# Attention's output product, residual, modulation and the second layer's routing in one block, by tiles of 128 tokens

## The diff under test

The output product, its norm and the residual leave the attention block; `modulate` and `route` go. A new block `out_and_route` does all of it tile by tile: while TensorE multiplies tile 1, tile 0 is normed, added, modulated and turned; while tile 1 is modulated and turned, tile 0's groups and experts are chosen and its six scatters issued. Router, shared and modulation rows are loaded during attention and waited for before its block ends. The first two experts' weights are loaded once the output product is done. The shared expert's second product moves into the experts' block, and its buffer from `hT` to `kT`. The load of the fourth expert's weights waits for that product too. Core of the diff:

```diff
-def modulate(nc, m, io, tag, layer, half, tiles, store, early):
-
...
         norm_rows_load(sp, m, 1, 1, 1, m.rows_in)
+        router(sp)
+        shared(sp)
+        sp.wait_ge(m.router_in, 32)
+        sp.wait_ge(m.sh_in, 48)
+        sp.wait_ge(w_out_in, 32)
+        sp.wait_ge(m.rows_in, 32)
...
             mm.then_inc(oT_done, 1)
-        pe.wait_ge(w_out_in, 32)
-        pe.wait_ge(o_out, 2 * HEADS)
-        for qt in range(2):
-            pe.wait_ge(oT_out, qt + 1)
-            for n in range(2):
-                for k in range(KC):
-                    mm = pe.matmul(m.ps[:, 4 + 2 * qt + n, :], oT[:, k, qt * P:(qt + 1) * P], value_weights(m)[:, n, k, :], start=(k == 0), stop=(k == KC - 1))
-            mm.then_inc(y_done, 1)
 
...
         r = moe_memory(nc, ctx, m, 1, 2)
-        r.shared = m.hT[:].rearrange("p a b -> p (a b)")
+        flat = m.kT[:].rearrange("p h n -> p (h n)")
+        r.shared, r.shh = flat, flat[:, 2 * D:3 * D].rearrange("p (f n) -> p f n", f=2)
         r.xg = sb("xg", [P, UNROLL, D])
-        route(nc, m, io, r)
+        out_and_route(nc, m, io, r)
...
-def route(nc, m, io, r):
-
+def out_and_route(nc, m, io, r):
...
+                sp.dma_start(G[:], m.MOD[1, 0, 2, :].partition_broadcast(P)).then_inc(gate_in, 16)
...
-                    if n == 2:
-
-                        sp.wait_ge(logits_done, 1)
+                sp.dma_start(m.TAB.rearrange("(p b r) c -> p b (r c)", p=P, b=8), empty[:].unsqueeze(1).broadcast_to([P, 8, NE])).then_inc(filled, 16)
+                sp.wait_ge(y_done, nt)
+                for n in range(2):
                     expert_load(sp, m, io, r, n, n)
...
+                sp.wait_ge(h_done, nt)
+                sp.wait_ge(logits_done, nt)
+                expert_load(sp, m, io, r, 2, 2)
                 sp.wait_ge(tabled, 16 * TOPK * nt)
                 sp.dma_start(r.table[:], m.TAB.rearrange("(b p e) c -> b p e c", p=P, e=NE)[0]).then_inc(r.table_in, 16)
 
...
+                for t in range(nt):
+                    pool.wait_ge(row_ready, t + 1)
+                    for k in range(TOPK):
+                        pool.indirect_dma_start(out=m.TAB, out_offset=bass.IndirectOffsetOnAxis(ap=row[:, t, k:k + 1], axis=0), in_=m.val[:, t * TOPK + k, :], in_offset=None,
                                                 bounds_check=ROWS * NE - 1, oob_is_err=False, compute_op=ALU.bypass).then_inc(tabled, 16)
+                pool.wait_ge(h_stored, 16 * nt)
                 pool.wait_ge(tabled, 16 * TOPK * nt)
...
+            def _(pe):
+                def turn(t):
+                    pe.wait_ge(h_done, t + 1)
+                    if t:
+                        pe.wait_ge(lt_out, t)
+                        pe.wait_ge(scored, t)
+                    for k in range(KC):
+                        mm = pe.transpose(m.ps[:, 4 + 2 * (k // 4), (k % 4) * P:(k % 4 + 1) * P], hp[t][:, k * P:(k + 1) * P], m.ident[:])
+                    mm.then_inc(turned, 1)
+
+                def logits(t):
+                    pe.wait_ge(hT_done, t + 1)
+                    for k in range(KC):
+                        mm = pe.matmul(m.ps[0:NE, 4, 0:P], m.rw[:, k, :], hT[:, k, t * P:(t + 1) * P], start=(k == 0), stop=(k == KC - 1))
+                    mm.then_inc(logits_done, 1)
...
+                def places(t):
+                    pe.wait_ge(sel_done, t + 1)
+                    if t:
+                        pe.wait_ge(placed, t)
+                    for q in range(t):
+                        pe.matmul(m.ps[:, 7, NE:2 * NE], ones[:], selb[:, q, :], start=(q == 0), stop=False)
+                    pe.matmul(m.ps[:, 7, NE:2 * NE], tri[:], selb[:, t, :], start=(t == 0), stop=True).then_inc(pos_done, 1)
+
...
+                for t in range(nt):
+                    for n in range(2):
+                        for k in range(KC):
+                            if (t, n, k) == (1, 1, 3):
+                                turn(0)
+                            mm = pe.matmul(m.ps[:, 2 * t + n, :], oT[:, k, t * P:(t + 1) * P], w_out[:, n, k, :], start=(k == 0), stop=(k == KC - 1))
+                    mm.then_inc(y_done, 1)
+                pe.wait_ge(m.router_in, 32)
+                logits(0)
+                turn_logits(0)
+                turn(1)
+                pe.wait_ge(ones_done, 3)
+                places(0)
+                logits(1)
+                turn_logits(1)
+
+                def shared_up(f, w):
+                    for k in range(KC):
+                        mm = pe.matmul(m.ps[:, f, w * SEQ:(w + 1) * SEQ], (wg, wu)[w](m, SHARED)[:, k, f * P:(f + 1) * P], hT[:, k, :], start=(k == 0), stop=(k == KC - 1))
+                    mm.then_inc(sh_gu, 1)
+
+                pe.wait_ge(m.sh_in, 48)
+                shared_up(0, 0)
+                shared_up(0, 1)
+                places(1)
+                for t in range(nt):
+                    mm = pe.matmul(m.ps[:, 5, 0:NE], ones[:], selb[:, t, :], start=(t == 0), stop=(t == nt - 1))
+                mm.then_inc(count_done, 1)
+                shared_up(1, 0)
+                shared_up(1, 1)
...
+                def turned_copy(t):
+                    act.wait_ge(turned, t + 1)
+                    act.activation(hT[:, :, t * P:(t + 1) * P].rearrange("p (b k) n -> p b k n", b=2),
+                                   m.ps[:, 4:8, :].rearrange("p (b a) (k n) -> p b a k n", a=2, k=4)[:, :, 0], ACT.Copy).then_inc(hT_done, 1)
+                    act.dma_start(m.H2[t * P:(t + 1) * P, :], hp[t]).then_inc(h_stored, 16)
...
+                y_norm(0)
+                x_norm(0)
+                turned_copy(0)
+                y_norm(1)
+                scores(0)
+                x_norm(1)
+                turned_copy(1)
+                scores(1)
...
+                def residual(t):
+                    dve.wait_ge(y_std, t + 1)
+                    dve.reciprocal(rstd[:, t:t + 1], std[:, t:t + 1]).then_inc(y_rec, 1)
+                    dve.wait_ge(y_rec, t + 1)
+                    y = bank2(m, 2 * t)
+                    dve.scalar_tensor_tensor(y, y, rstd[:, t:t + 1], G[:], ALU.mult, ALU.mult).then_inc(y_scaled, 1)
+                    dve.wait_ge(y_scaled, t + 1)
+                    dve.tensor_tensor(m.X[:, t, :], m.X[:, t, :], y, ALU.add).then_inc(x_done, 1)
+
+                def modulated(t):
+                    dve.wait_ge(x_std, t + 1)
+                    dve.reciprocal(rstd_x[:, t:t + 1], std_x[:, t:t + 1]).then_inc(x_rec, 1)
+                    dve.wait_ge(x_rec, t + 1)
+                    if t:
+                        dve.wait_ge(h_done, t)
+                    dve.scalar_tensor_tensor(h[:], m.X[:, t, :], rstd_x[:, t:t + 1], A[:, 0, :], ALU.mult, ALU.mult).then_inc(h_scaled, 1)
+                    dve.wait_ge(h_scaled, t + 1)
+                    dve.tensor_tensor(hp[t].rearrange("t (k p) -> t p k", k=KC), h[:].rearrange("t (p k) -> t p k", k=KC),
+                                      B[:, 0, :].rearrange("t (p k) -> t p k", k=KC), ALU.add).then_inc(h_done, 1)
...
+                def groups(t):
+                    dve.wait_ge(scored, t + 1)
...
+                def select(t):
+                    for mask, op in ((gm, ALU.mult), (neg, ALU.add)):
+                        link(dve.tensor_tensor(as_grid(bi), as_grid(bi), mask.unsqueeze(2).broadcast_to(grid), op))
+                    link(dve.max(top, bi))
...
+                        last = dve.scalar_tensor_tensor(pick[:, k], rank[:, t, :], float(k + 1), Q, ALU.is_equal, ALU.mult)
+                    link(last)
+                    link(dve.tensor_reduce(rowf, pick, AX.X, ALU.add))
+                    dve.tensor_copy(row[:, t, :], rowf).then_inc(row_ready, 1)
...
+                dve.wait_ge(gate_in, 16)
+                residual(0)
+                dve.wait_ge(m.rows_in, 32)
+                modulated(0)
+                residual(1)
+                groups(0)
+                modulated(1)
+                select(0)
+                groups(1)
+                select(1)
+                shared_mid(0)
+                counts()
+                gates()
+                shared_mid(1)
...
             sp.wait_ge(gathered[0], 16)
+            sp.wait_ge(sh_y, nt)
             expert_load(sp, m, io, r, SHARED, SHARED)
...
-        for t in range(nt if nt > 2 else 0):
+        for t in range(nt):
...
-            if nt > 2:
-                pe.wait_ge(sh_out, nt)
+            pe.wait_ge(sh_out, nt)
...
         moe_then_attention(nc, m, io, r)
-        modulate(nc, m, io, "m11", 1, 1, range(2), True, shared_weights(m, io, 1))
-        recycle(nc, m, (m.sh_in, m.router_in))
+        recycle(nc, m, (m.sh_in, m.router_in, m.rows_in))
         moe_then_out(nc, m, io)
```

More of the change, by code:

```diff
@@ L412, in norm_rows_load @@
         eng.dma_start(B[:, s, :], m.MOD[layer, s, 3 * half, :].partition_broadcast(P)).then_inc(done, 16)
-def modulate(nc, m, io, tag, layer, half, tiles, store, early):
[L420 to L483, removed]
-                    for k in range(KC):
```

(191 more changed lines are left out.)

111 lines of the change are left out of this document (18 added, 93 removed).

## The program it belongs to

```python
yx = diff_attn_out(diff_attention_core(qx, k_all, v_all, lam), da_subln_g[j], lam_init, da_w_out[j])
...
x = x + m_lat[2] * rms_norm(yx, norm_g[i, 1])
tok = (rms_norm(x, norm_g[i, 2]) * (1.0 + m_lat[4]) + m_lat[3]).reshape(-1, dm)
y = moe_ffn(tok, ...)

def moe_ffn(h, router_w, router_b, w_gate, w_up, w_down, sh_gate, sh_up, sh_down):
    scores = jax.nn.sigmoid(jnp.matmul(h, router_w))
    biased = scores + router_b
    ...   # the best 4 of 8 groups by their two best experts, then the best 6 experts
    gates = gates / jnp.sum(gates, axis=-1, keepdims=True) * ROUTED_SCALE
    ...   # every chosen expert on its tokens, weighted by the gates
    shared = swiglu(h, sh_gate, sh_up, sh_down)
    return routed + shared
```

## Where the time went without the edit

| | before |
|---|---|
| median of 3 runs | 1862.35 us (1858.76 to 1866.22) |
| profiled execution | 1864.64 us, span 1862.9 us |
| TensorE busy | 1497.4 us, 80% of the span |
| VectorE busy | 902.5 us, 48% |
| ScalarE busy | 436.0 us, 23% |
| GpSimd busy | 360.1 us, 19% |
| granted TensorE clock, mean | 0.906 of full speed |
| memory traffic | 559.63 MB, 300 GB/s on average |

### Profiler output for the unedited kernel

One profiled execution on the slowest core, in us unless ns is written; L12 is line 12 of the kernel. 1 busy time (PEld: TensorE's weight loads), 2 busy tenths in 40 slices (PEclk: granted clock), 3 DMA queues, 4 the chain that ended last, 5 costly groups with the idle time before them and its releaser, 6 DMA issues. The chain is left out here.

```text
span 1862.9 us, 27679 instructions
## 1 busy us (share of the span) xinstructions
PE 1497.4 (80%) x7171; PEld 718.6 (39%) x7172; DVE 902.5 (48%) x1946; ACT 436.0 (23%) x890; POOL 360.1 (19%) x596
## 2 busy tenths in 40 slices
PE   5998897987997777887838998865977778878782
PEld 1334335543443333333314564533433333333331
DVE  1797246654654444545426026534544454544454
ACT  3022232121122222112214104520222222222222
POOL 1011023332122222222100000004322222222211
PEclk7999999898998889998968999987998998999897
DMA  8847755499999999999878200046999999999995
GB/s 340 320 173 272 268 178 227 164 381 384 388 379 381 392 382 382 366 366 386 317 259 326 90 0 23 1 168 247 383 403 398 411 395 379 373 405 392 372 357 189
DMA packets 108518, 559.63 MB, mean 300 GB/s; under 512 B 20720, under 2 KB 22304, under 8 KB 52654
## 3 DMA queue, kind: packets, MB, share of 16 engines
q1 hardware_dynamic: 86838, 515.53, 71.7%
q0 software_dynamic: 19200, 37.90, 6.2%
q10 hardware_dynamic: 2424, 5.53, 0.8%
HBM read 543.57 MB, written 32.10 MB: 309 GB/s over the span
## 5 line engine op out<-in xcount | busy, mean ns | idle before, releaser
L1772 PE MATMUL ps<-W,moe_xT 128*64 128x256 f32 x1984 | 283.7, 432 | 115.4 <-issue 72.3
L1855 DVE STREAM_TRANSPOSE att_qT<-att_v 32x256 f32<-32x256 f32 x616 | 268.1, 435 | 63.8 <-issue 48.4
L1772 PE MATMUL ps<-W,att_qT 128*64 128x256 f32 x1632 | 234.5, 433 | 73.9 <-issue 54.7
L1855 DVE STREAM_TRANSPOSE moe_xT<-moe_xg 32x256 f32<-32x256 f32 x528 | 229.7, 435 | 72.1 <-issue 49.8
L1772 PEld LDWEIGHTS ps<-W,moe_xT 128*64 128x64 f32 x1984 | 146.8, 148 | 252.4 <-issue 199.4
L1772 PEld LDWEIGHTS ps<-W,att_qT 128*64 128x64 f32 x1632 | 121.2, 149 | 186.2 <-issue 143.7
L1873 DVE TENSOR_TENSOR att_tmp<-att_tmp,ps 128x256 f32<-128x256 f32 x64 | 27.0, 421 | 236.7 <-ACT att_tmp L1898 236.5
L1873 DVE TENSOR_TENSOR moe_hf<-moe_sl,ps 128x256 f32<-128x256 f32 x64 | 26.9, 421 | 227.2 <-ACT moe_sl L1898 227.1
L1775 PE MATMUL ps<-W,att_qT 128*128 128x512 f32 x208 | 107.9, 664 | 19.4 <-issue 10.4
L1820 PE MATMUL ps<-W,moe_hfT 128*64 128x512 f32 x496 | 116.9, 592 | 3.0 <-issue 3.0
L1820 PE MATMUL ps<-W,att_pdT 128*64 128x512 f32 x408 | 96.5, 594 | 0.0
(11 more groups left out here) (347 smaller groups left out, 1640.3 us busy)
## 6 DMA issues: line engine op xcount, KB each, us to landing
W<-in_moe_w_gate SPq DMA_DIRECT2D x128, 1024.0 KB, 13.6
W<-in_moe_w_up SPq DMA_DIRECT2D x128, 1024.0 KB, 25.5
W<-in_moe_w_down SPq DMA_DIRECT2D x128, 1024.0 KB, 20.9
W<-in_ada_w SPq DMA_DIRECT2D x48, 1024.0 KB, 6.9
W<-in_da_w_qkv SPq DMA_DIRECT2D x6, 2048.0 KB, 10.4
W<-y_scratch SPq DMA_DIRECT2D x12, 1024.0 KB, 14.9
W<-in_cf_w_in SPq DMA_DIRECT2D x3, 2048.0 KB, 24.7
W<-y_scratch SPq DMA_DIRECT2D x12, 512.0 KB, 5.4
```

The costliest lines, as they stand in the source:

```text
L1772: mm = pe.matmul(up_bank(s)[j * SMALL:(j + 1) * SMALL, :, 0, :], xT[:, s % 2, k, 0:SMALL], up_weights(s, k)[:, :, j, :], start=(k == 0), s ...
L1855: last = dve.transpose(xT[p * BLK:(p + 1) * BLK, s % 2, :, t * BLK:(t + 1) * BLK], xg[t * BLK:(t + 1) * BLK, s, :].rearrange("t (k p) -> t ...
```

## Timing with the edit

New time over old: 0.9955, so close to no change.

The changed kernel took 1852.3 us (median of 6 runs, 1849.42 to 1855.78) against 1860.87 us for the kernel before in the same comparison: a ratio of 0.9955, 95% interval 0.9943 to 0.9967, or 8.6 us less. Of the runs of the kernel before that stand beside the first three experiments, one took 7971.34 us, and the ratios leave it out.

What follows compares the result with a forecast made beforehand. Between attention and the second layer's experts one chain, not bandwidth, was taken to bound the kernel. Rows 2 us sooner plus 7.5 for scatters, plus 0.5 to 1, gave about 10 us less: 1852 us, range 1844 to 1860.

Steps and rivals of the forecast that it cites:

- the sum: Total gain forecast between attention and the second layer's experts: 2 + 7.5 = 9.5, plus 0.5 to 1, about 10 us.
- the serial list of scatters starts with tile 0: On GpSimd after the last rows: six scatters already out, so 7.7 us remain of 15.1; the larger gain, 7.5 us.
- A shift of the first expert carries through to the end: From the first expert's product to the kernel's end: a shift there reaches the end almost one for one.
- Rows 2 us sooner: Tile 1's table rows, ahead of its scatters: ready near 1260.5 us instead of 1262.42, 2 us sooner.
- the product's later start: Ending the attention block before the output product delays that product by an estimated 3.5 us.
- the transposes inside the product: Tile 0's transposes, put into the output product, add 2 us to it.
- tile 1's norm, residual and modulation: After the output product, with tile 0's group choice between them: about 11 us.
- its transposes and copy: Tile 1's transposes and copy, after its modulation: 3 us.
- its logits and sigmoid: Tile 1's logits and sigmoid, after its transposes and copy: 5 us.
- its own choice: Tile 1's choice, last before its rows: estimated 9 us for one tile, where both tiles took 11.5.
- The lower clock: New barrier slows TensorE: output product up to 28 us longer, kernel near 1880 us; held unlikely, slower by over 0.5% 0.07.
- 0.5 to 1 us for a TensorE kept busy ahead of the experts: Shared product just ahead of the experts keeps TensorE busy, adding 0.5 to 1 us to the gain.

Runs made afterwards that it cites:

- the first three experiments: Changed kernel with all scatters after both tiles' rows (1859.54 us); with first experts' weights asked for 17 us later (1854.39); with seven idle-time matmuls added (1851.67).

## Afterwards

### Why the prediction was right, and which terms were mis-sized

**The time and the direction held.** Forecast were 1852 us, between 1844 and 1860; measured were 1852.3 us and a gain of 8.6 us, where the sum said 9.5 to 10.5. That the time fits to 0.3 us is in part luck: the forecast set out from 1862.35 us, and the kernel before took 1860.87 in the comparison. The gain of 0.45% also lies within 0.5%, an outcome that was given a chance of 0.37, where faster by over 0.5% was given 0.56. The changed kernel as it is, measured once more beside the kernel before on one chip, had a gain of 0.59% (ratio 0.9941, 0.9922 to 0.9959), so the two measurements lie on either side of that bound.

**Main cause: the serial list of scatters starts with tile 0.** Each of the twelve scatters costs GpSimd 1.28 us, and nothing can read the table ahead of the last one. The prediction had 7.7 us of scatters left after the last rows, in place of 15.1; measured are 7.5 (1261.43 to 1268.91 us). With this overlap alone undone, and all the other tile-by-tile work and the earlier weight loads kept, the kernel took 1859.54 us, ratio 0.9995 (0.9982 to 1.0007) to the kernel before: the gain is gone, to within what the runs can measure. The wait from the last rows to the first expert's product was 30.6 us before, 23.1 in the changed kernel and 30.7 with the scatters held back.

**A shift of the first expert carries through to the end: right.** From its first product to the end of the span lie 569.3 to 570.3 us in six of seven traced executions (566.9 in the seventh), while that product started anywhere between 1274.85 and 1293.04 us in those six. From 1308.67 us on, the changed kernel's chain of waits shows long waits for weights; each load waits for a slot that an earlier expert sets free, so it fits that the whole stream moves with the first expert.

**"Rows 2 us sooner": mis-sized.** They came 1.8 us sooner on the clock of the trace, but 0.9 of that had been won before the stretch began, where executions of the same code lie up to 4.8 us apart. 0.9 us is left, and the kernel that does product, residual, modulation and choice tile by tile (the piping), but without the overlap of the scatters, is not measurably faster than the one before. So the largest part of the change gave little by itself: by the interval at most 0.2%, about 3 us. The prediction's own terms put the rows at 1259.8 us (the product's end at 1231.8, then 11 + 3 + 5 + 9), where it wrote 1260.5; the product ended at 1231.42. The terms behind it: the product's later start was put at 3.5 us and took 2.8 (6.22 us from the transposes' start instead of 3.47); the transposes inside the product were put at 2 us and took 1.1; tile 1's norm, residual and modulation were put at 11 us and took 10.6, its transposes and copy at 3 and took 3.1, its logits and sigmoid at 5 and took 5.6; its own choice was put at 9 us and took 10.0 (1250.67 to 1260.64). Of these 10.0, 1.8 are a wait for a small count product that stands behind half of the shared expert's product on TensorE. That half took 8.96 us here; in the four other traces with the same order of work in which it took 7.2, the choice took 8.2 to 8.5 us, so the wait comes with the lower clock.

**The lower clock: it came, but small.** The fear was that the new barrier drops TensorE to its lower clock and the output product loses up to 28 us. Its first 54 matmuls took 26.09 us; at the 439 ns of before (28.12 us / 64) they would have taken 23.7, so 2.4 us were lost, which the 1.6 us by which the later start and the transposes were over-estimated partly hid. The kernel with the scatters held back, the same code up to the rows, needed 23.41 us for these matmuls and had no wait in tile 1's choice, and its traced execution reached the rows 4.5 us sooner. In the changed kernel, after 8.1 us of idle TensorE, tile 1's transposes and logits took 1.97 and 3.67 us where tile 0's had taken 1.10 and 1.96. The mean granted clock was 0.64 from 1231 to 1249 us and 0.74 from 1249 to 1257. The kernel before had 0.56 from 1231 to 1249 us too, so the lower clock is not new in this stretch. Filling the gap of 8.1 us with matmuls of no use brought the shorter durations back in its trace, but the kernel took 1851.67 us, ratio 0.9957; with the 6 us wait behind the shared expert's first product filled as well it took 1850.68 us, where the changed kernel on the same chip took 1848.92: no gain. Both traced executions were the fastest of their kernel's runs, and in the second one tile 1's logits took 3.63 us in spite of the filling.

**"0.5 to 1 us for a TensorE kept busy ahead of the experts": did not reach the end.** The shared expert's second product, which was to keep it busy, itself ran slowly (9.77 us; 7.11 where the gap ahead of it was filled). The first expert's opening 48 matmuls did take 7.26 us instead of 7.99, but from their start to the end the trace has 570.3 us where it had 569.9.

**The earlier weight loads give no gain by themselves.** The kernel that has them but holds the scatters back is not measurably faster than the one before. Asked for 17 us later, with the overlap of the scatters kept, they leave the kernel at 1854.39 us, ratio 0.9961 (0.9943 to 0.998), so by the medians (a gain of 6.2 us) the larger part of the gain does not need them. In its one trace, though, the last scatters and the read of the table ran beside the weights and landed later, and the last rows were 29.1 us ahead of the first expert's product instead of 23.1; how much of the gain rests on having the weights through by then stays open.

### What to carry to other kernels

Where a list of serial, fixed-cost steps stands between a result and its first reader, split the result so that the list starts with its first half: what counts is the part of the list left after the last result. Doing the computation ahead of it tile by tile was worth little by itself here: it ends a block ahead of a product, leaves TensorE idle in between (2.55 and 8.1 us), and a choice for one tile costs 8.2 to 10.2 us where the choice for both had cost 11.5. Undo the overlap alone to see which of the two paid. And take the size of a gain from the timed runs: by their traces the two kernels with filled gaps reached the rows 4.5 to 4.7 us sooner than the changed kernel, and they were not faster.

### What the runs showed of the hardware

- The landing of a small scatter depends on whether the DMA engines carry weights at the same time. Beside a stream of weights the median from issue to landing was 5.4 us (the first seven scatters of the kernel before), 6.1 (the first six of the changed kernel), and 6.4 and 5.9 (both halves with the first experts' weights asked for 17 us later). With the stream over it was 2.1 us (the last five of the kernel before, the last six of the changed kernel), as in the kernel with the scatters held back, where the stream had ended when they began:

```profile
table_scratch<-val,out_row POOLq DMA_INDIRECT x12, 2.1
```

  The read of the 64 KB table took 4.9 us beside the weights, 1.7 in the changed kernel and 1.8 with the scatters held back. The Trainium skill, "DMA: Bandwidth & Descriptors", section "Queues, rings and completion order", states that each engine takes packets in turn from the queues that have work; a scatter that waits its turn behind weight packets would fit these numbers, but no trace here shows the turns themselves. The same page, section "Anatomy of one DMA — SWDGE (gpsimd) path", gives about 2.0 us as the fixed cost of one such DMA; the undisturbed 2.1 agrees.
- The same 54 matmuls of the output product, behind the same barrier and 2.55 us of idle time, took 26.09, 23.41, 26.00, 25.11, 25.11 and 23.41 us in six traces. The mean granted clock over them was 0.90 in the two of 26 us, 0.93 in the two of 25.11 and 1.00 in the two of 23.41: how far the clock falls there differs between executions.
